# FFN2 with its weights held in the array in column halves, and the small matrix products split the same way

## The chip, the cores and the metric

One Trainium2 chip, all 8 cores. Each core computes one eighth of the tokens (64 of 512) of the last stages and, because attention needs them, all 512 tokens of the first ones; no core talks to another. The metric is the device time of the slowest core, in microseconds (us).

## The reference

One decoder layer in float32: model width 1024, 512 tokens, 256 memory tokens.

```
h = x + 1/2 * SwiGLU_1(RMSNorm(x))                     # 1024 -> 2 x 2816 -> 1024
h = h + W_out [ ConvGroup(n) || DiffAttnGroup(n) ]     # n = RMSNorm(h)
h = h + MemoryCrossAttention(RMSNorm(h), RMSNorm(mem)) # 4 heads, 256 memory tokens
h = h + 1/2 * SwiGLU_2(RMSNorm(h))                     # FFN2, the stage that is changed
y = RMSNorm_final(h)
```

with `swiglu(x) = (silu(x @ Wg) * (x @ Wu)) @ Wdown`. FFN2 multiplies the 64 tokens of a core by 1024 x 5632 and 2816 x 1024 weights, 34.6 MB in float32.

## The kernel before, in words

The weights come as a fixed list of tiles (`PLAN`), each 128 partitions x 2048 float32 (1 MB). SyncE issues the transfer of tile n as soon as the tile that had its buffer before has been used (`w_used`); TensorE (PE) walks through the same list in `use(kind, i, n)`. ScalarE (ACT) and VectorE (DVE) walk through it too, in their own `after(kind, i, n)`, and wait on semaphores. Nothing is scheduled automatically: the order on each engine is the order in which the code is written.

- **FFN1, keys, values** (`gu1`, `down1`, `k`, `v`, to about 461 us): each product is three fp32r products of 512 columns (L1201 to L1203). The change leaves them alone.
- **The later stages** (`out`, `xq`, `xk`, `xv`, `xo`, then `gu2` and `down2`) work on the core's own 64 tokens. `own_product` (L1208) holds 128 x 64 activations in the array and moves 512 columns of weights past them. With 64 columns held it fills half of the array, so the program sends even chunks to PSUM partitions 0 to 63 and odd ones to 64 to 127: the two halves of the array work side by side. The result is in *rows* (tokens on partitions), as two partial sums. ACT or DVE copies the bank to SBUF (`copy_rows`, L491 and L913), and `fold_rows` (L1220) turns it with four products, each holding a 128 x 128 block of the rows and moving the 64 columns of `fold_1`, which adds the two halves and brings the features back to partitions. 29 such turns stand in the program: 4 for `out` and `xq`, 8 for `xk`, 4 for `xv` and `xo`, 11 for `gu2`, 2 for `down2`.
- **Small products** of the attention hold 128 x 128 and move 64 to 256 columns: `fold_probs` (L1268), `attend` (L1283), `sum_over_partitions` (L1244), `x_scores` (L1310), `x_turn` (L1322), `mix` (L1332), the two turns of u and q (L1414, L1422), and the filler `keep_busy` (L1316).
- **FFN2**: 22 tiles `gu2` and 11 tiles `down2`. Two `gu2` tiles make one unit (gate and up of 256 features): 8 products of 512 columns, then, three tiles later, the turn of the unit, then DVE scales it (`scale_2`, L981), ACT takes its silu (L558) and DVE multiplies (`hidden_2`, L986). A `down2` tile is 256 rows of the weight and adds to all 1024 outputs; after the last one both banks are copied (L491, L913) and turned, DVE adds them to h (L920), and the final norm follows (squares L519, L936; sum L1244; root L523; L826; y L1165; store).

A float32 matmul of the program is two passes in the profile, each with its own weight load and its own matmul record: an L1208 product of 512 columns shows as two LDWEIGHTS and two MATMUL records.

Of the kernel before, what the change touches and what calls it, by code (L numbers as in the profile page):

```python
# [29 lines left out]
P = 128  # L30
# [38 lines left out]
UNITS += [("gu2", i) for i in range(FC // 2)] + [("down2", b) for b in range(2)]  # L69
UNIT = {unit: u for u, unit in enumerate(UNITS)}  # L70
UNITS_2 = FC // 2


def rows_bank(unit):

    kind, b = unit
    if kind == "xk":
        return b % 4
    if kind == "gu2":
        return (6, 7, 1)[b % 3]  # L80
    return {"q": 0, "out": 2, "xq": 4, "xv": 6, "xo": 2, "down2": 2}[kind] + b


def fold_bank(unit):

    kind, b = unit
    if kind == "xk":
        return 4 + b % 4
    if kind == "gu2":
        return 4 + b % 2  # L90
    return {"out": 0, "xq": 6, "xv": 0, "xo": 4, "down2": 4}[kind] + b
# [103 lines left out]
def hybrid_layer(nc, xT, memT, mem, positions, columns, constants, weights, out):  # L195
    base = (nc.sbuf_base + 63) // 64 * 64

    with ExitStack() as ctx:
# [121 lines left out]
        own_n_done = sem("own_n_done")  # L320
        q_copied, q_turned, q_evac, q_swapped, q_parts, q_done = map(sem, (
# [130 lines left out]
        def _(act):  # L452
# [107 lines left out]
            def ffn2_step(step, n):  # L560

                if step % 2 == 0:
                    half = step // 2
                    if 0 <= half - 1 < UNITS_2 and half % 2 == 1:
                        copy_rows("gu2", half - 1, n - 1)
                    if 0 <= half - 3 < UNITS_2:
                        gate_silu(half - 3)
                if step == 2 * UNITS_2 + 6:

                    load_table(ACT.Sqrt)  # L570

            def after(kind, i, n):
# [120 lines left out]
                elif kind == "gu2":  # L693
# [4 lines left out]
                    ffn2_step(i, n)  # L698
                elif kind == "down2":
                    ffn2_step(FC + i, n)  # L700
                    if i == FC // 2 - 1:
                        copy_rows("down2", 1, n)
                        own_square(2, 0)
                        own_square(2, 1)
                        own_root(2)
# [103 lines left out]
        def _(dve):  # L809
# [105 lines left out]
            def add_own(phase, b, factor):  # L915
                c0, unit = 4 * b, (("out", "xo", "down2")[phase], b)
                dve.wait_ge(folded, UNIT[unit] + 1)
                if phase == 0:
                    dve.wait_ge(own_copied, 1)
                dve.scalar_tensor_tensor(out=h_own[:, c0:c0 + 4, :], in0=folded_out(unit), scalar=factor,  # L920
# [55 lines left out]
            def scale_2(b):  # L976

                dve.wait_ge(folded, UNIT["gu2", b] + 1)
                if b >= 2:
                    dve.wait_ge(gu_hidden, b - 1)  # L980
                dve.tensor_tensor(gu[:, b % 2, :, :], folded_out(("gu2", b)), each(own_r[:, :], 4),  # L981
# [6 lines left out]

            def ffn2_step(step, n):

                half = step // 2
                if step % 2 == 0 and 0 <= half - 1 < UNITS_2 and half % 2 == 0:
                    copy_rows("gu2", half - 1, n - 1)
                if step % 2 == 1:
                    if 0 <= half - 2 < UNITS_2:
                        scale_2(half - 2)
                    if 0 <= half - 3 < UNITS_2:
                        hidden_2(half - 3)

            def after(kind, i, n):  # L1000
# [144 lines left out]
                elif kind == "gu2":  # L1145
# [6 lines left out]
                    ffn2_step(i, n)  # L1152
                elif kind == "down2":
                    ffn2_step(FC + i, n)
                    if i == FC // 2 - 1:
                        copy_rows("down2", 0, n)
                        add_own(2, 0, 0.5)
                        add_own(2, 1, 0.5)
                        own_reduce(2, 0)
                        own_reduce(2, 1)  # L1160
                        own_gain(2, 0)
# [27 lines left out]
        def _(pe):  # L1189
# [52 lines left out]
            def sum_over_partitions(dst, chunks):  # L1242
                for m, chunk in enumerate(chunks):
                    last = pe.matmul(dst, ones[:, :], chunk, start=m == 0, stop=m == len(chunks) - 1)  # L1244
# [19 lines left out]
            def fold_probs(h):  # L1264

                pe.wait_ge(fold_set, h + 1)
                for k in range(TT):
                    last = pe.matmul(bank[:, 4 + h, k * OWN:(k + 1) * OWN], probs[:, h, k * P:(k + 1) * P],  # L1268
                                     fold[:, h, :], start=True, stop=True)
                last.then_inc(turned, 1)  # L1270

            def attend(h):
# [4 lines left out]
                for k in range(TT):  # L1277
                    if h == 0:
                        if k % 2:
                            pe.wait_ge(v_dve, k // 2 + 1)  # L1280
                        else:
                            pe.wait_ge(v_act, k // 2 + 1)
                    last = pe.matmul(attended(h // 2)[:, h % 2 * OWN:(h % 2 + 1) * OWN], v[:, k, h * P:(h + 1) * P],  # L1283
                                     aT[:, h, k, :], start=k == 0, stop=k == TT - 1)
# [19 lines left out]
            def x_scores(p):  # L1304
# [4 lines left out]
                for c in range(DC):  # L1309
                    last = pe.matmul(bank[:, p, 0:M], xk[:, c, heads], memT_raw[:, c, :], start=c == 0, stop=c == DC - 1)  # L1310
# [6 lines left out]

            def x_turn(p):

                pe.wait_ge(xfold_set, p + 1)  # L1320
                for t in range(MT):
                    last = pe.matmul(bank[:, 6 + t, p * P:(p + 1) * P], xp[:, p, t * P:(t + 1) * P], xfold[:, p, :],  # L1322
                                     start=True, stop=True)
                last.then_inc(xp_turned, 1)

            def mix():
# [3 lines left out]
                for j in range(DC):  # L1330
                    for t in range(MT):
                        last = pe.matmul(bank[:, MIXED_BANK[j], 0:M], mem_raw[:, t, j * P:(j + 1) * P],  # L1332
                                         pT[:, t, :], start=t == 0, stop=t == MT - 1)
# [316 lines left out]
```

## Time and profile before

| what | value |
|---|---|
| runs shown | 623.89, 644.46, 643.13 us (median 643.13) |
| the profiled execution | 622.25 us, span 620.5 us |
| PE busy | 602.6 us, 97% |
| weight loads (PEld) | 443.0 us, 71% |
| DVE, ACT, POOL | 44%, 28%, 19% |
| HBM read | 105.38 MB, 170 GB/s over the span |

The cores' spans are 617.8 to 620.5 us. "PE" records are matmuls and "PEld" records are weight loads; both belong to TensorE. A record's length holds its way through the array, so the distance from one start to the next tells the pace, not the mean length. Stages by time: FFN1 to 384 us, keys and values to 462, the rest of attention and `out` to 475, cross attention to 538, FFN2 to the end. "Unit" in the text below is a pair of `gu2` tiles.

### The profile page before, as it was taken

Reading aid. Unit: us, or ns where it says so; the run is one execution under the profiler, and the core shown is the slowest. Engines: PE = TensorE matmul, PEld = TensorE weight load, DVE = VectorE, ACT = ScalarE, POOL = GpSimd, SP = SyncE. Lnnn points to the kernel's source line nnn. Section 1 sums busy time; section 2 is a strip of 40 time slices with the busy share of each in tenths; the row PEclk is TensorE's granted clock in tenths of the full one; section 3 lists DMA queues with packets and bytes.
Section 4 is the critical chain, followed back from the end, with each engine's and each line's share of the span. In section 5 each row is a group of like instructions: output and inputs, shape, how many; then the busy total and the mean of one; then the engine's idle time right before and its main releaser. Section 6 shows DMA issues by size and latency. Waiting matters only on the chain.

```text
span 620.5 us, 6659 instructions; the slowest of 8 cores (617.8 to 620.5 us)
## 1 busy us (share of the span) xinstructions
PE 602.6 (97%) x2800; PEld 443.0 (71%) x2800; DVE 273.2 (44%) x346; ACT 171.6 (28%) x232; POOL 116.3 (19%) x72
## 2 busy tenths in 40 slices
PE   6799999999999999999999999999999999999995
PEld 5578888888888888888888876488684587444432
DVE  4747564354434535353534437929423231211202
ACT  6444221222213122131232116720352231221011
POOL 4499993000000000000000004368000000000000
PEclk7889999999999999999999999999999999999998
DMA  7994131321314123131222314964699998999700
GB/s 226 321 335 168 68 136 68 100 105 69 135 69 133 71 88 116 69 135 35 91 80 83 120 68 169 309 207 149 213 323 324 343 345 288 324 342 345 250 2 17
DMA packets 18160, 106.08 MB, mean 171 GB/s; under 512 B 2769, under 2 KB 3921, under 8 KB 6098
## 3 DMA queue, kind: packets, MB, share of 16 engines
q1 hardware_dynamic: 18128, 105.65, 49.9%
q8 instruction: 22, 0.36, 0.2%
q14 instruction: 8, 0.07, 0.0%
q10 hardware_dynamic: 2, 0.00, 0.0%
HBM read 105.38 MB, written 0.26 MB: 170 GB/s over the span
## 4 chain that ended last, share of the span: by engine, by line
PE 94%; DVE 3%; DMA 1%; ACT 1%; issue 0%; SPq 0%; DVEq 0%; ACTq 0%
PE bank L1201 22%; PE bank L1202 21%; PE bank L1203 21%; PE bank L1208 16%; PE bank L1220 5%; PE bank L1238 2%; DVE n_lo L830 1%; PE bank L1310 1%; PE bank L1332 1%; DMA hT<-in_xT 1%; DVE w_lo L1173 1%; PE bank L1244 1%; PE bank L1316 1%; PE bank L1261 1%; PE bank L1268 1%; PE bank L1262 1%
## 5 line engine op out<-in xcount | busy, mean ns | idle before, releaser
L1201 PE MATMUL bank<-n_hi,w_hi 128*128 128x512 f32 x384 | 153.0, 398 | 7.4 <-DVE w_lo L1173 7.4
L1202 PE MATMUL bank<-n_lo,w_hi 128*128 128x512 f32 x384 | 151.6, 395 | 0.0
L1203 PE MATMUL bank<-n_hi,w_lo 128*128 128x512 f32 x384 | 151.3, 394 | 0.0
L814 DVE TENSOR_TENSOR w_lo<-w_raw,w_hi 128x2048 fp32r<-128x2048 f32 (+1 forms) x37 | 83.0, 2249 | 33.7 <-ACT w_hi L456 33.7
L1201 PEld LDWEIGHTS bank<-n_hi,w_hi 128*128 128x128 f32 x384 | 73.3, 191 | 24.5 <-issue 5.0
L456 ACT ACTIVATE w_hi<-w_raw 128x2048 fp32r<-128x2048 f32 (+1 forms) x37 | 68.6, 1860 | 71.6 <-PE bank L1203 67.1
L1203 PEld LDWEIGHTS bank<-n_hi,w_lo 128*128 128x128 f32 x384 | 73.4, 191 | 15.7
L1202 PEld LDWEIGHTS bank<-n_lo,w_hi 128*128 128x128 f32 x384 | 73.5, 191 | 15.4 <-issue 0.2
L1201 PE MATMUL bank<-h_hi,w_hi 128*128 128x512 f32 x176 | 68.6, 390 | 1.7 <-issue 1.7
L1202 PE MATMUL bank<-h_lo,w_hi 128*128 128x512 f32 x176 | 68.5, 389 | 0.0
L1203 PE MATMUL bank<-h_hi,w_lo 128*128 128x512 f32 x176 | 68.5, 389 | 0.0
L1208 PE MATMUL bank<-w_raw,op_a 128*64 128x512 f32 x240 | 56.1, 601 | 0.3 <-DVE op_a L903 0.2
L754 POOL COPY ss<-gate 128x512 f32<-128x512 f32 x1 | 0.6, 612 | 277.1 <-ACT gate L476 277.1
L1009 DVE TENSOR_TENSOR up<-bank,r_bc 128x512 f32<-128x512 f32 x22 | 15.2, 690 | 79.9 <-PE bank L1203 79.9
L1032 DVE SCALAR_TENSOR_TENSOR hT<-bank,hT 128x512 f32<-128x512 f32 x48 | 31.9, 686 | 31.4 <-PE bank L1203 31.4
L584 ACT ACTIVATE h_hi<-hf 128x512 fp32r<-128x512 f32 x22 | 13.9, 632 | 100.6 <-DVE hf L1012 100.6
L1220 PEld LDWEIGHTS bank<-const,rows 128*128 128x128 f32 x232 | 27.7, 191 | 19.2 <-issue 11.7
L1201 PEld LDWEIGHTS bank<-h_hi,w_hi 128*128 128x128 f32 x176 | 33.0, 188 | 9.2 <-issue 2.4
L1203 PEld LDWEIGHTS bank<-h_hi,w_lo 128*128 128x128 f32 x176 | 33.0, 188 | 6.9
L1202 PEld LDWEIGHTS bank<-h_lo,w_hi 128*128 128x128 f32 x176 | 33.0, 188 | 6.8
L1208 PEld LDWEIGHTS bank<-w_raw,op_a 128*64 128x64 f32 x240 | 15.6, 136 | 26.5 <-issue 25.3
L582 ACT ACTIVATE gate<-gate 128x512 f32<-128x512 f32 x22 | 13.9, 632 | 74.1 <-DVE gate L1007 74.1
(188 smaller groups left out, 615.5 us busy)
## 6 DMA issues: line engine op xcount, KB each, us to landing
w_raw<-in_weights SPq DMA_DIRECT2D x94, 1024.0 KB, 10.7
hT<-in_xT SPq DMA_DIRECT2D x4, 512.0 KB, 7.8
w_raw<-in_weights SPq DMA_DIRECT2D x4, 256.0 KB, 7.8
memT_raw<-in_memT SPq DMA_DIRECT2D x1, 1024.0 KB, 25.4
w_raw<-in_weights SPq DMA_DIRECT2D x2, 512.0 KB, 3.6
mem_raw<-in_mem SPq DMA_DIRECT2D x1, 1024.0 KB, 10.9
const<-in_constants SPq DMA_DIRECT2D x1, 416.5 KB, 14.4
out_yT<-y SPq DMA_DIRECT2D x1, 256.0 KB, 2.6
```

The source lines that it names most:

```text
L456: act.activation(w_hi[HI_SLOT[n]][:, 0:w], w_raw[RAW_SLOT[n]][:, 0:w], ACT.Copy).then_inc(w_hi_act, 1)
L582: act.activation(gate[:, i % 2, :], gate[:, i % 2, :], ACT.Silu).then_inc(silu_done, 1)
L584: act.activation(h_hi[:, i % H_SLOTS, :], hf[:, i % 2, :], ACT.Copy).then_inc(h_hi_done, 1)
L814: dve.tensor_tensor(w_lo[s][:, 0:w], w_raw[s][:, 0:w], w_hi[HI_SLOT[n]][:, 0:w].bitcast(F32), ALU.subtract).then_inc(w_lo_dve, 1)
L1009: dve.tensor_tensor(up[:, b, :], bank[:, 2 * b + 1, :], r_bc[:, :], ALU.mult).then_inc(up_scaled, 1)
L1032: dve.scalar_tensor_tensor(out=hT[:, c, :], in0=bank[:, 4 + j, :], scalar=0.5, in1=hT[:, c, :], op0=ALU.mult, op1=ALU.add).then_inc(hT_rea ...
L1201: pe.matmul(dst, w[0], x[0], start=first, stop=False)
L1202: pe.matmul(dst, w[0], x[1], start=False, stop=False)
L1203: return pe.matmul(dst, w[1], x[0], start=False, stop=last)
L1208: return pe.matmul(dst[half, :], x, w, start=c < 2, stop=c >= count - 2)
L1220: last = pe.matmul(bank[:, fold_bank((kind, b)), c * OWN:(c + 1) * OWN], rows[:, UNIT[kind, b] % 2, c * P:(c + 1) * P], fold_1, start=True ...
L1238: last = pe.matmul(bank[:, to, :], n_own[:, c, :], own_cols(n, k * 4 * P, 4 * P), start=c == 0, stop=c == DC - 1)
```

## The change

`halved(dst, w, x, start, stop)` is new: a product with 128 columns held becomes two with 64 held, one into PSUM partitions 0 to 63 and one into 64 to 127, with the same moving operand.

1. In FFN2 the weights are held (128 x 128 blocks, halved) and the 64 tokens move. A `gu2` tile now is one chunk of 128 gate and 128 up features with all 1024 rows: 16 halved products. The result stands in features on partitions at once, so the 11 + 2 copies of rows and their turns are gone, and DVE's `scale_2` reads the bank after the unit's second tile.
2. `down2` tiles are laid out by output chunk: the 176 blocks in the order (output chunk, row chunk), 16 to a tile. The first four chunks are complete in tile 5, and DVE and ACT work on them in tile 6, beside PE. The first 22 blocks already need all of `hid`.
3. The turns that stay, and the small products listed above, are halved in place.
4. The start of FFN2: tile 0's first half, the last turn of `xo`, tile 1's first half, and only then the second halves.

```diff
+        def gate_up_2(b):
+            if b == 0:
+                return bank[:, 4:8, 0:OWN]
+            return bank[:, 1 + (b - 1) % 3, 0:4 * OWN].rearrange("p (c q) -> p c q", c=4)
+        def ffn2_out(b):
+            return bank[:, 4 + b, 0:4 * OWN].rearrange("p (c q) -> p c q", c=4)
...
             def scale_2(b):
-                dve.wait_ge(folded, UNIT["gu2", b] + 1)
+                dve.wait_ge(w_used, AT["gu2", 2 * b + 1] + 1)
...
                 elif kind == "down2":
-                    ffn2_step(FC + i, n)
-                    if i == FC // 2 - 1:
-                        copy_rows("down2", 0, n)
+                    if i == 6:
                         add_own(2, 0, 0.5)
+                        own_reduce(2, 0)
+                        own_gain(2, 0)
+                    elif i == FC // 2 - 1:
                         add_own(2, 1, 0.5)
...
+            def halved(dst, w, x, start, stop):
+
+                pe.matmul(dst[0:OWN, :], w[:, 0:OWN], x, start=start, stop=stop)
+                return pe.matmul(dst[OWN:P, :], w[:, OWN:P], x, start=start, stop=stop)
+
             def fold_rows(kind, b):
                 rows_copied(kind, b)
                 for c in range(4):
-                    last = pe.matmul(bank[:, fold_bank((kind, b)), c * OWN:(c + 1) * OWN],
-                                     rows[:, UNIT[kind, b] % 2, c * P:(c + 1) * P], fold_1, start=True, stop=True)
+                    last = halved(bank[:, fold_bank((kind, b)), c * OWN:(c + 1) * OWN],
+                                  rows[:, UNIT[kind, b] % 2, c * P:(c + 1) * P], fold_1, True, True)
...
                 for c in range(DC):
-                    last = pe.matmul(bank[:, p, 0:M], xk[:, c, heads], memT_raw[:, c, :], start=c == 0, stop=c == DC - 1)
+                    last = halved(bank[:, p, 0:M], xk[:, c, heads], memT_raw[:, c, :], c == 0, c == DC - 1)
...
+            def gate_up_half(c, k0):
+                n = AT["gu2", c]
+                for j in range(2):
+                    for k in range(k0, k0 + 4):
+                        last = halved(gate_up_2(c // 2)[:, 2 * j + c % 2, :], own_cols(n, k * 2 * P + j * P, P),
+                                      op_a[:, k, :], k == 0, k == DC - 1)
+                return last
...
                 elif kind == "gu2":
-                    if i < 2:
-                        pe.wait_ge(own_gained, 2 + i + 1)
-                    if i >= 6 and i % 2 == 0:
-                        rows_copied("gu2", i // 2 - 3)
-                    own_tile(n, ("gu2", i // 2), i % 2, op_a,
-                             (lambda: fold_rows("xo", 1)) if i == 0 else None)
-                    if i == 1:
+                    if i == 0:
+                        pe.wait_ge(own_gained, 3)
+                        gate_up_half(0, 0)
+                        fold_rows("xo", 1)
+                    elif i == 1:
+                        gate_up_half(1, 0)
+                        pe.wait_ge(own_gained, 4)
+                        gate_up_half(0, 4).then_inc(w_used, 1)
+                        gate_up_half(1, 4).then_inc(w_used, 1)
                         own_sums(1)
-                    ffn2_fold(i)
+                    else:
+                        if i >= 8 and i % 2 == 0:
+                            pe.wait_ge(gu_scaled, i // 2 - 2)
+                        for j in range(2):
+                            for k in range(DC):
+                                last = halved(gate_up_2(i // 2)[:, 2 * j + i % 2, :], own_cols(n, k * 2 * P + j * P, P),
+                                              op_a[:, k, :], k == 0, k == DC - 1)
+                        last.then_inc(w_used, 1)
                 elif kind == "down2":
-                    pe.wait_ge(gu_hidden, i + 1)
-                    for b in range(2):
-                        for k in range(2):
-                            c = 2 * i + k
-                            last = own_product(bank[:, rows_bank(("down2", b)), :], c, hid[:, c, :],
-                                               own_cols(n, k * D + b * 4 * P, 4 * P), FC)
+                    for m in range(TILE // P):
+                        o, c = divmod(i * (TILE // P) + m, FC)
+                        if o == 0 and c % 2 == 0:
+                            pe.wait_ge(gu_hidden, c // 2 + 1)
+                        last = halved(ffn2_out(o // 4)[:, o % 4, :], own_cols(n, m * P, P), hid[:, c, :], c == 0,
+                                      c == FC - 1)
+                        if (o, c) == (3, FC - 1):
+                            last.then_inc(down_half, 1)
                     last.then_inc(w_used, 1)
-                    ffn2_fold(FC + i)
                     if i == FC // 2 - 1:
-                        fold_rows("down2", 0)
-                        fold_rows("down2", 1)
                         own_sums(2)
...
         elif kind == "gu2":
-            r0, c0 = c % 2 * D // 2, c // 2 * 2 * P
-            t = block_of(w["ffn2_w_gu"], r0, r0 + D // 2, (c0, c0 + 2 * P), (FF + c0, FF + c0 + 2 * P))
+            t = block_of(w["ffn2_w_gu"], 0, D, (c * P, (c + 1) * P), (FF + c * P, FF + (c + 1) * P))
...
         elif kind == "down2":
-            t = block_of(w["ffn2_w_down"], c * 2 * P, (c + 1) * 2 * P, (0, D))
+            parts = [divmod(c * (TILE // P) + m, FC) for m in range(TILE // P)]
+            t = np.concatenate([w["ffn2_w_down"][r * P:(r + 1) * P, o * P:(o + 1) * P] for o, r in parts], axis=1)
```

On PE, from the last `gu2` tiles into `down2`, before (`w_raw` with a number is a weight buffer; `xN` repeats a row):

```order
L1208 MATMUL bank<-w_raw_124,op_a 64x512 [waits rows_dve,w_landed14]
L1208 MATMUL bank<-w_raw_124,op_a 64x512 x3
L1220 MATMUL bank<-const,rows 128x64 [waits rows_act,gu_scaled]
L1220 MATMUL bank<-const,rows 128x64 x3
L1208 MATMUL bank<-w_raw_118,op_a 64x512 [waits w_landed8]
L1208 MATMUL bank<-w_raw_118,op_a 64x512 x3
L1208 MATMUL bank<-w_raw_110,hid 64x512 [waits gu_hidden,w_landed0]
L1208 MATMUL bank<-w_raw_110,hid 64x512 x3
```

And the same place of the changed program, where L1221 and L1222 are the two halves in `halved`:

```order
L1221 MATMUL bank<-op_a,w_raw_124 64x64 [waits gu_scaled,w_landed14]
L1222 MATMUL bank<-op_a,w_raw_124 64x64
...
L1221 MATMUL bank<-op_a,w_raw_118 64x64 [waits w_landed8]
L1222 MATMUL bank<-op_a,w_raw_118 64x64
...
L1221 MATMUL bank<-hid,w_raw_110 64x64 [waits gu_hidden,w_landed0]
L1222 MATMUL bank<-hid,w_raw_110 64x64
```

A tile was 4 matmuls of 512 columns and, every second tile, 4 of a turn. It now is 32 matmuls of 64 columns, the halves in turn, with no turn between.

The end of PE's program, before:

```order
L1208 MATMUL bank<-w_raw_122,hid 64x512 [waits gu_hidden,w_landed12]
L1208 MATMUL bank<-w_raw_122,hid 64x512 x3
L1220 MATMUL bank<-const,rows 128x64 [waits rows_dve]
L1220 MATMUL bank<-const,rows 128x64 x3
L1220 MATMUL bank<-const,rows 128x64 [waits rows_act]
L1244 MATMUL bank<-sq_parts,ones 128x64 [waits own_parts]
```

And now:

```order
L1221 MATMUL bank<-hid,w_raw_122 64x64 [waits w_landed12]
L1222 MATMUL bank<-hid,w_raw_122 64x64
...
L1221 MATMUL bank<-sq_parts,ones 64x64 [waits own_parts]
L1222 MATMUL bank<-sq_parts,ones 64x64
```

The two turns and the waits for copied rows are gone from the end; the sum of the final norm follows the last weight block at once.

## Rows read from the trace of the kernel before

**Rows 1.** The page: busy time of the engines, and the chain by engine.
```profile
PE 602.6 (97%) x2800; PEld 443.0 (71%) x2800; DVE 273.2 (44%) x346; ACT 171.6 (28%) x232; POOL 116.3 (19%) x72
PE 94%; DVE 3%; DMA 1%; ACT 1%; issue 0%; SPq 0%; DVEq 0%; ACTq 0%
```

**Rows 2.** Windows: stretch, PE, PEld, DVE, ACT, POOL, PE clock, DMA share, GB/s.
```profile
570.00:580.00 10.00, 10.00 (x54) 4.30 (x52) 1.94 (x5) 1.10 (x3) 0.00 (x0) 1.00 0.99 341
600.00:610.00 10.00, 10.00 (x48) 3.30 (x46) 0.00 (x0) 0.00 (x0) 0.00 (x0) 1.00 0.01 2
```

**Rows 3.** Groups by line from 500 us: busy us, mean ns; idle before, releaser.
```profile
L1220 PEld LDWEIGHTS bank<-const,rows 128*128 128x128 f32 x158 | 19.0, 191 | 13.5 <-issue 9.3 <-DVE rows L913 3.3 <-ACT rows L491 0.8
L1208 PEld LDWEIGHTS bank<-w_raw,op_a 128*64 128x64 f32 x176 | 11.6, 136 | 20.2 <-issue 19.5
...
L913 DVE COPY rows<-bank 128x512 f32<-128x512 f32 x9 | 6.2, 692 | 31.2 <-PE bank L1208 28.3 <-PE bank L1220 2.8
...
L981 DVE TENSOR_TENSOR gu<-bank,own_r 128x256 f32<-128x256 f32 x11 | 4.7, 425 | 34.4 <-PE bank L1220 34.4
L558 ACT ACTIVATE gu<-gu 128x128 f32<-128x128 f32 x11 | 3.4, 306 | 14.9 <-DVE gu L981 14.9
L986 DVE TENSOR_TENSOR hid<-gu 128x128 f32<-128x128 f32 x11 | 3.1, 283 | 0.2 <-ACT gu L558 0.2
```

**Rows 4.** Timeline (start, length, engine, line), one gate/up unit and the next turn.
```profile
577.25 1.10 PE L1220 MATMUL bank<-const,rows 128*128 128x64 f32 x8
578.29 3.65 PE L1208 MATMUL bank<-w_raw,op_a 128*64 128x512 f32 x16
581.87 1.10 PE L1220 MATMUL bank<-const,rows 128*128 128x64 f32 x8
```

**Rows 5.** Timeline of weight loads in `down2`.
```profile
596.76 0.20 PEld L1208 LDWEIGHTS bank<-w_raw,hid 128*64 128x64 f32 x4
...
603.68 0.14 PEld L1208 LDWEIGHTS bank<-w_raw,hid 128*64 128x64 f32 x2 [0.29 <-issue]
...
609.26 0.14 PEld L1208 LDWEIGHTS bank<-w_raw,hid 128*64 128x64 f32 x2 [0.29 <-issue]
```

**Rows 6.** Timeline of PE: turns in runs of 8, 16 and 32 records.
```profile
476.65 1.10 PE L1220 MATMUL bank<-const,rows 128*128 128x64 f32 x8
477.68 2.80 PE L1208 MATMUL bank<-w_raw,op_b 128*64 128x512 f32 x12
491.17 2.00 PE L1220 MATMUL bank<-const,rows 128*128 128x64 f32 x16
498.76 3.96 PE L1220 MATMUL bank<-const,rows 128*128 128x64 f32 x32
```

**Rows 7.** Timeline of PE: the start of FFN2.
```profile
538.60 1.08 PE L1208 MATMUL bank<-w_raw,op_a 128*64 128x512 f32 x4
...
540.64 3.08 PE L1208 MATMUL bank<-w_raw,op_a 128*64 128x512 f32 x12
```

**Rows 8.** Timeline: end of `down2`, copies, turns, second sum.
```profile
596.76 13.95 PE L1208 MATMUL bank<-w_raw,hid 128*64 128x512 f32 x64
...
610.76 0.60 ACT L491 ACTIVATE rows<-bank 128x512 f32<-128x512 f32 x1 [11.61 <-PE bank L1208]
...
613.55 0.42 DVE L920 SCALAR_TENSOR_TENSOR h_own<-bank,h_own 128x256 f32<-128x256 f32 x1 [0.47 <-PE bank L1220]
```

**Rows 9.** Timeline of PE: small products of the attention.
```profile
450.19 1.89 PE L1268 MATMUL bank<-fold,probs 128*128 128x64 f32 x16
...
463.02 3.12 PE L1283 MATMUL bank<-aT,v 128*128 128x64 f32 x26 [0.23 <-DVE v L898]
...
470.74 2.79 PE L1208 MATMUL bank<-w_raw,op_a 128*64 128x512 f32 x12 [0.22 <-DVE op_a L903]
```

**Rows 10.** Windows as in rows 2: the pause of the transfers and their end.
```profile
520.00:522.00 2.00, 2.00 (x15) 1.30 (x15) 0.48 (x1) 0.47 (x1) 0.00 (x0) 1.00 0.13 53
586.00:587.00 1.00, 1.00 (x9) 0.51 (x5) 0.00 (x0) 0.00 (x0) 0.00 (x0) 1.00 0.08 33
```

**Rows 11.** The page: the queue that fetches instructions (packets, MB, share).
```profile
q8 instruction: 22, 0.36, 0.2%
```

More of the change, by code:

```diff
@@ L88, in fold_bank @@
         return 4 + b % 4
-    if kind == "gu2":
-        return 4 + b % 2
-    return {"out": 0, "xq": 6, "xv": 0, "xo": 4, "down2": 4}[kind] + b
+    return {"out": 0, "xq": 6, "xv": 0, "xo": 0}[kind] + b
 MIXED_BANK = (6, 7, 2, 3, 4, 5, 0, 1)
@@ L1243, in sum_over_partitions @@
                 for m, chunk in enumerate(chunks):
-                    last = pe.matmul(dst, ones[:, :], chunk, start=m == 0, stop=m == len(chunks) - 1)
+                    last = halved(dst, ones, chunk, m == 0, m == len(chunks) - 1)
                 return last
@@ L1267, in fold_probs @@
                 for k in range(TT):
-                    last = pe.matmul(bank[:, 4 + h, k * OWN:(k + 1) * OWN], probs[:, h, k * P:(k + 1) * P],
-                                     fold[:, h, :], start=True, stop=True)
+                    last = halved(bank[:, 4 + h, k * OWN:(k + 1) * OWN], probs[:, h, k * P:(k + 1) * P],
+                                  fold[:, h, :], True, True)
                 last.then_inc(turned, 1)
@@ L1282, in attend @@
                             pe.wait_ge(v_act, k // 2 + 1)
-                    last = pe.matmul(attended(h // 2)[:, h % 2 * OWN:(h % 2 + 1) * OWN], v[:, k, h * P:(h + 1) * P],
-                                     aT[:, h, k, :], start=k == 0, stop=k == TT - 1)
+                    last = halved(attended(h // 2)[:, h % 2 * OWN:(h % 2 + 1) * OWN], v[:, k, h * P:(h + 1) * P],
+                                  aT[:, h, k, :], k == 0, k == TT - 1)
                 last.then_inc(pv_done, 1)
@@ L1316, in keep_busy, with keep_halves_busy @@
                     pe.matmul(bank[:, to, 0:P], ones[:, :], ones[:, :], start=True, stop=True)
+            def keep_halves_busy(times, to):
+                for _ in range(times):
+                    halved(bank[:, to, 0:P], ones, ones[:, :], True, True)
             def x_turn(p):
@@ L1321, in x_turn @@
                 for t in range(MT):
-                    last = pe.matmul(bank[:, 6 + t, p * P:(p + 1) * P], xp[:, p, t * P:(t + 1) * P], xfold[:, p, :],
-                                     start=True, stop=True)
+                    last = halved(bank[:, 6 + t, p * P:(p + 1) * P], xp[:, p, t * P:(t + 1) * P], xfold[:, p, :],
+                                  True, True)
                 last.then_inc(xp_turned, 1)
@@ L1421, in use @@
                             for h in range(HEADS):
-                                turn = pe.matmul(bank[:, 0, h * OWN:(h + 1) * OWN], q_rows[:, h * P:(h + 1) * P], fold_1,
-                                                 start=True, stop=True)
+                                turn = halved(bank[:, 0, h * OWN:(h + 1) * OWN], q_rows[:, h * P:(h + 1) * P], fold_1,
+                                              True, True)
                             turn.then_inc(q_turned, 1)
```

84 lines of the change are left out of this document (38 added, 46 removed).

## The prediction

> **What bounds the kernel now.** I read the busy shares and the chain first: PE is busy 97% of the span and is 94% of the chain that ends last [rows 1]. So what shortens PE's own stream shortens the kernel, unless something late takes its place. The windows show that the granted clock is 1.00 (its upper level, 2.4 GHz) in FFN2, and that the transfers, at 341 GB/s from 570 to 580 us, are idle from 600 on [rows 2]: at the end the weights wait for PE, not PE for weights. The timeline of a gate/up unit then gives its price: a turn starts at 577.25, the 16 records of the next unit at 578.29, the next turn at 581.87. That is 4.62 us per unit of 32 weight blocks (128 x 128), 1.04 for the turn and 3.58 for the products [rows 4].
>
> **The two paces.** In the 512-column form two records, one for each half of the array, pass every 0.429 us: from 603.68 to 609.26 there are 13 steps [rows 5]. That is 0.107 us per 128 x 128 block, set by the moving columns. 16 records at this pace are 3.43 us, so each stretch between turns carries 0.15 more for the change of form, and the turn itself 1.04: the block costs 4.62 / 32 = 0.144 us all told. A turn's product holds 128 columns and moves 64. A run of 32 records (16 products) lasts 3.96 us and one of 8 lasts 1.10: 24 more records cost 2.86, 0.119 each, 0.24 per product. Alone, 8 records take 1.03 to the next start, 0.26 per product [rows 6]. Moving 64 columns at the pace above is 0.054 per pass; so the weight load, not the matmul, sets this 0.119.
>
> **What a halved product costs.** The trace has no product with both operands small in halves, so I bound it. Per pass two loads of 64 columns and two matmuls of 64 columns are due. Below: if the loads hide, the moving columns remain, 0.107 per product [rows 5]. Above: if the halves do not overlap, four loads at half of a full load's 0.119 are 0.24 [rows 6], no gain over a whole product. The nearest row is the start of a run of 64-column loads, where four loads, two for each half, occupy 0.20 us [rows 5]. One such load lasts 0.136 on average [rows 3], so the second pair starts within 0.06 of the first. Two passes are 0.12. A load of 64 columns is also 0.055 shorter than one of 128 (136 against 191 ns, [rows 3]), half a load's pace again. I take half of what a turn's product takes, between 0.12 (in long runs) and 0.13 (alone) [rows 6]: **0.125 us**. Both ends stay for the range.
>
> The Trainium skill, "TensorE: Matmul & The Clock Gate", section "The mechanism", says that a weight load overlaps a running matmul only when their row groups differ, or goes to the background buffer. In the 512-column form, where all products share their row group, the loads start every 0.429 us inside matmuls that never pause [rows 5], so the background buffer serves here; had load and matmul to take turns, a product would be 2 x (0.06 + 0.054) = 0.23.
>
> **The sum, part by part.**
>
> *FFN2's products.* Before, 538.60 [rows 7] to 610.76 [rows 8]: 72.16 us. After: 22 x 16 + 11 x 16 = 528 halved products x 0.125 = 66.0; the last `xo` turn, 4 x 0.125 = 0.5; the norm's sum, 2 x 0.125 = 0.25. The wait for `own_gained` inside the second tile stays: the 12 records from 540.64 to the sum take 3.0 against 2.57, of which 0.15 is the change of form [rows 7]. The new order puts 8 products (1.0 us) before that wait; the turn's add and gain take about as long, so I leave 0.1. Sum 66.85, **gain 5.3**. All of it is on PE's path.
>
> *What PE may newly wait for here.* `scale_2` now starts at the unit's second tile; a unit lasts 32 x 0.125 = 4.0 us and scale, silu and product are 0.42 + 0.31 + 0.28 on DVE and ACT [rows 3], and banks are reused after three units: no wait. At the seam `down2` needs chunk 20 of `hid` after 20 products, 2.5 us, against a chain of about 1.4: no wait either, 1 us to spare. The 13 removed copies of rows lie on ACT and DVE, beside PE: nothing, except at the end.
>
> *The end.* Before, PE stops at 610.76 and the second add of h starts at 613.55, after copy and turn [rows 8]. After, it starts when the last product ends; the first half has been added, squared and summed in tile 6, under PE. **Gain 2.8.** From that add to the store nothing else on the chain changes (square, reduce, sum, root, inverse, y): 6.95 us.
>
> *Turns that stay, 403 to 538 us.* Seven stand alone: 1.03 and 0.15 for the change of form become 0.5; 0.68 x 7 = 4.8. Two of the `xk` turns run as 16 records (2.00 long, 1.93 to the next start, [rows 6]): 1.07 each with the change of form, 2.1. The last run of 32 records, 3.8, shrinks to about 2.3, not 2.0: the third and fourth group must wait for ACT's and DVE's copies (0.60 [rows 8] and 0.69 [rows 3]), which were hidden by a longer turn; 1.5. Sum **8.4**.
>
> *Attention.* `fold_probs`, twice 16 records of about 1.8 us [rows 9], in halves 1.0, but now with a change of form among fp32r products (0.15): 1.3. `attend`: 26 records at 0.114 after the wait for v at 463.02 [rows 9]: 3.0 becomes 1.6; the wait for v stays. Of this 1.4 I give back 0.4: at 470.74 PE already waits 0.22 for DVE's `op_a` [rows 9], whose chain starts at the head sums and is not shortened. 1.0. The norm sums of the convolution, the heads and the tokens are some 14 whole products; by halves they give 0.12 each, 1.7, less 1.0 for seven changes of form: 0.7. The turns of u and q, two short runs among fp32r products, I set at nothing. Sum **3.0**.
>
> *256 columns.* In `x_scores` and `mix` the moving columns take 0.214 per record at the pace of rows 5, more than a load's 0.119 [rows 6]: the array was full, and only changes of form go, three or four times 0.15: **0.5**. `keep_busy` is cover for the softmax between; its halving counts nothing.
>
> Total 5.3 + 2.8 + 8.4 + 3.0 + 0.5 = 20.0. The sum is made against the profiled execution's own 622.25 us (1.75 around its span of 620.5): **602 us**. The runs shown lie at 623.89, 643.13 and 644.46, so that execution stands 0.3% under the lowest and 3.2% under the median.
>
> **The transfers.** They end by 587 us [rows 10]. By the sum above the last tile's 16 products start at 620.5 - 20.0 - 6.95 - 2.0 = 591.6 on the span's clock. So 5 us are left, and a little more as the pause at 520 us (53 GB/s for 2 us, [rows 10]) shrinks when PE frees buffers earlier. Transfers set a floor, not the forecast.
>
> **Rivals.**
>
> 1. *The halves overlap in full, or nearly* (my forecast): 0.107 to 0.135 per product. All halved 64-column products are 528 + about 110, so 0.01 is 6.4 us. 0.107 would give 591, but the last weights hold it at 587 + 2 + 6.95 + 1.75 = 597 or, with the pause gone, 595. 0.135 gives 609.
>
> 2. *Partial overlap*: 0.14 to 0.175 per product. At 0.156 the gain is gone (638 x 0.031 = 20): 612 to 634, near 621. For it: turns of one shape already vary between 0.119 per record in a long run and 0.129 alone [rows 6], so short operations do not hold one pace.
>
> 3. *Slower: PE cannot be fed.* A halved product is four loads and four matmuls, 8 instructions in 0.125 us, 64 per us. The densest run of the trace is rows 6's 32 pairs in 3.96 us, 16 per us, and that run could draw on what had been queued. In FFN2 the old form issues 48 in 4.62 us. If every load and matmul pair costs 0.06 at the issuing end, or the halves serialise in the array, a product is 0.24 and the time 602 + 638 x 0.115 = 675. It is slower by 2% from 0.177 on. Instructions are fetched in 22 packets of 16 KB [rows 11]; 528 products need 264 KB more or less at once, a packet per 4 us, while the weights fill the DMA engines, and a packet that comes late stops PE. Against it: four 64-column loads with their matmuls between them did start within 0.07 us [rows 5], so neither array nor decoder is slow in a short burst.
>
> The Trainium skill, "TensorE: Matmul & The Clock Gate", section "Wait — 56ns, not 53.3ns?", says that a matmul decoded by the sequencer's software takes about 62 ns, and that without that decoding starts are never closer than about 25 ns. By the first, a product's four matmuls are about 0.25 us and this rival holds; by the second, 0.10, and it does not. No row here sustains enough short matmuls to tell which applies.
>
> 4. *The change is hidden*: waits for DVE, ACT or weights eat the gain in the middle stages. Only the 8.4 and 3.0 are exposed to it; with both halved, 608. It lies inside the first range.
>
> **How the numbers follow.** Forecast (1 and 4) 0.50, at 602. Partial overlap 0.20, nearly all of it within 2% (610 to 635, about what a measurement of this kernel can tell from no change). Fed too slowly 0.30, of which a third between 635 and 650 and the rest towards 675. So faster 0.50, same 0.21, slower 0.29. Range: 594 (the floor of the transfers) to 650, which leaves the dear end of rival 3 out, 0.2. The likeliest case alone is 595 to 610. The runs shown are 3.3% apart among themselves; a spread like that above 602 ends at 622 and is within the range.
>
> **What would show each step.** In FFN2 64-column matmul records at four per 0.12 to 0.13 us, two at a time, and tiles every 2.0 us; PEld busy over 80% there. No L491 or L913 copies after `xo`. The second add within 0.1 us of PE's last product, the end 7 us later. Isolated turns of 0.5 us. The last weights landing some us before their use. **Wrong** would be: records of one half at a time; PE idle or slow with "issue" behind it and loads not back to back; a gap every 256 instructions; a wait of PE for `w_landed` in `down2`; or a clock below 1.00 in FFN2.

## The result and the profile after

The changed kernel's time is 628.88 us in the median of its 20 runs against 624.68 for before. The ratio is 1.0067, with a 95% interval of 1.0044 to 1.0089: slower by two thirds of a per cent. (In some executions of either kernel the cores of a die show a lower granted clock and the time is some per cent longer; the ratios here leave these out, the medians do not.) The profiled execution took 626.99 us, its span on the slowest core 625.1, against 622.25 and 620.5 before: 4.6 us more of span, where 20 us less were forecast.

The page of after, in the lines that answer to [rows 1, 11]:

```profile
PE 587.0 (94%) x4890; PEld 467.2 (75%) x4890; DVE 266.7 (43%) x340; ACT 168.3 (27%) x225; POOL 115.9 (19%) x72
PE 91%; issue 4%; DVE 3%; DMA 2%; ACT 0%; SPq 0%; ACTq 0%
q8 instruction: 38, 0.62, 0.4%
```

PE is busy 15.6 us less than before and yet ends later. A new item stands in the chain, "issue" at 4%: time in which PE waited for nothing that the profile shows. And the instruction queue fetched 38 packets instead of 22 [rows 11]; 0.62 MB / 38 is 16 KB each, in both kernels.

Where the time went, by stage:

| stretch | before | after | difference |
|---|---|---|---|
| start to the first FFN2 product | 538.60 | 527.07 | -11.5 |
| FFN2 to PE's last weight product | 72.2 | 91.3 | +19.2 |
| from there to the end | 9.7 | 6.7 | -3.0 |

So two of the forecast's three stages came out as worked out (11.9 and 2.8 were expected). All of the miss is in FFN2. The timeline of PE in FFN2, its rows with more than 0.3 us of idle time in front (start, length; the bracket is the idle time and what ended it):

```profile
535.00 0.26 PE L1221 MATMUL bank<-op_a,w_raw 128*64 128x64 f32 x1 [3.66 <-issue]
541.74 0.22 PE L1221 MATMUL bank<-op_a,w_raw 128*64 128x64 f32 x1 [0.34 <-issue]
548.21 0.22 PE L1221 MATMUL bank<-op_a,w_raw 128*64 128x64 f32 x1 [2.52 <-issue]
554.68 0.22 PE L1221 MATMUL bank<-op_a,w_raw 128*64 128x64 f32 x1 [2.52 <-issue]
562.35 0.37 PE L1221 MATMUL bank<-op_a,w_raw 128*64 128x64 f32 x1 [3.72 <-issue]
569.54 0.22 PE L1221 MATMUL bank<-op_a,w_raw 128*64 128x64 f32 x1 [0.81 <-issue]
576.68 0.27 PE L1221 MATMUL bank<-op_a,w_raw 128*64 128x64 f32 x1 [3.19 <-issue]
584.15 0.22 PE L1222 MATMUL bank<-op_a,w_raw 128*64 128x64 f32 x1 [1.98 <-issue]
```

Eight pauses, 18.7 us in all, at a beat of 6.5 to 7.7 us, and none after 584.15. Now one beat, four microseconds in which PE's clock was low, four in which it was not, and the end of the transfers (windows; columns as in [rows 2]):

```profile
548.21:554.68 6.47, 3.95 (x128) 3.81 (x128) 0.62 (x2) 0.31 (x1) 0.00 (x0) 1.00 1.00 336
536.00:540.00 4.00, 4.00 (x82) 4.00 (x80) 0.98 (x2) 1.91 (x3) 0.00 (x0) 0.50 0.97 342
591.00:595.00 4.00, 4.00 (x144) 4.00 (x142) 0.65 (x3) 0.48 (x2) 0.00 (x0) 1.00 0.02 4
586.00:587.00 1.00, 1.00 (x25) 1.00 (x23) 0.00 (x0) 0.00 (x0) 0.00 (x0) 0.50 0.06 25
```

From one pause to the next there are 128 matmuls and 128 weight loads: 256 instructions, one packet of the instruction queue. They take 3.95 us and PE gets them every 6.47, as long as the transfers run at 336 GB/s. After 587 the transfers are over, PE makes 144 records in 4 us without a break, and `down2`'s 176 products, from 597.6 to 618.1, take 20.5 us: 0.117 each. Around some of the pauses the granted clock fell to 0.50 of full, the lower of its two levels (1.2 GHz), for some microseconds; there PE made 82 records in 4 us.

The blocks can be seen in the instruction queue itself. The first row below is that queue in the changed kernel from 530 to 540 us, the second in e3 (the run without transfers, below) in the same stretch: packets, MB, time as a share of 16 engines.

```profile
q8 instruction: 2, 0.03, 1.2%
q8 instruction: 3, 0.05, 1.9%
```

In windows of 0.25 us, exactly one packet stands before each pause's end: in those that begin at 532.75, 539.00, 545.50, 552.25, 559.75, 567.00, 574.00 and 581.00, each 2.2 to 3.2 us before PE goes on. Once the transfers are over they come at 585.25, 589.50, 593.25 and 597.00, as fast as PE uses them. In the kernel before they stand near 529.5, 554.0 and 578.0 in this stage, 24 us apart. So the pauses are waits for instruction blocks.

This gives the account of FFN2: 358 halved products at 0.117 in the gate/up part are 41.9 us, but it took 70.5 (527.07 to 597.6). Of the 28.6 too many 18.7 are pauses. The blocks that began at 535.00, 562.35 and 576.68 lasted 6.4, 6.4 and 5.5 us instead of 3.95, which is 6.4 us for the lower clock; with the 3.4 us at 0.50 after 584.8 it is about 8 (estimate). The 2 that remain are for the most part the last record before each pause, which counts as busy for 0.2 us although nothing follows it.

### The profile page after: what moved, and what is told of

Read it like the earlier page. It is cut to its first block, busy times and chain, and to the rows that moved or that the text cites. A ratio compares the mean times of both kernels' runs of the same rounds, so it can differ in the third digit from the quotient of the medians.

```text
span 625.1 us, 10794 instructions; the slowest of 8 cores (619.1 to 625.1 us)
## 1 busy us (share of the span) xinstructions
PE 587.0 (94%) x4890; PEld 467.2 (75%) x4890; DVE 266.7 (43%) x340; ACT 168.3 (27%) x225; POOL 115.9 (19%) x72
## 4 chain that ended last, share of the span: by engine, by line
PE 91%; issue 4%; DVE 3%; DMA 2%; ACT 0%; SPq 0%; ACTq 0%
PE bank L1203 22%; PE bank L1205 21%; PE bank L1204 21%; PE bank L1221 13%; PE bank L1210 5%; PE bank L1222 4%; PE bank L1245 2%; DMA hT<-in_xT 2%; DVE n_lo L827 1%; PE bank L1268 1%; PE bank L1269 1%; DVE w_lo L1175 1%; DVE o_r L823 0%; PE bank L1258 0%; PE bank L1264 0%
## 5 line engine op out<-in xcount | busy, mean ns | idle before, releaser
L461 ACT ACTIVATE w_hi<-w_raw 128x2048 fp32r<-128x2048 f32 (+1 forms) x37 | 68.6, 1860 | 72.2 <-PE bank L1205 68.1
L1221 PE MATMUL bank<-op_a,w_raw 128*64 128x64 f32 x704 | 51.1, 243 | 17.0 <-issue 16.8
L1221 PEld LDWEIGHTS bank<-op_a,w_raw 128*64 128x64 f32 x704 | 49.8, 158 | 11.5 <-issue 11.3
L1222 PEld LDWEIGHTS bank<-op_a,w_raw 128*64 128x64 f32 x704 | 49.8, 158 | 9.5 <-issue 9.5
L1222 PE MATMUL bank<-op_a,w_raw 128*64 128x64 f32 x704 | 51.3, 244 | 2.0 <-issue 2.0
```

The costliest lines, as they stand in the source:

```text
L461: act.activation(w_hi[HI_SLOT[n]][:, 0:w], w_raw[RAW_SLOT[n]][:, 0:w], ACT.Copy).then_inc(w_hi_act, 1)
L1221: pe.matmul(dst[0:OWN, :], w[:, 0:OWN], x, start=start, stop=stop)
L1222: return pe.matmul(dst[OWN:P, :], w[:, OWN:P], x, start=start, stop=stop)
```

## The experiments

**Theory A**: a block of 256 PE instructions comes from HBM through the DMA engines, and takes about 6.5 us while these are full of weights; the old form of FFN2 uses a block in 25 us, the new one in 3.7. **Theory B**: short halved products are slow or interrupted for a reason of their own. **Theory C**: PE waits for weights that have not landed.

### e1 and e9: everything halved except FFN2's own products

FFN2 as before, `halved` in `fold_rows` and the small products as in the change:

```diff
--- the kernel before
+++ e1
             def fold_rows(kind, b):
-                    last = pe.matmul(bank[:, fold_bank((kind, b)), c * OWN:(c + 1) * OWN], ...
+                    last = halved(bank[:, fold_bank((kind, b)), c * OWN:(c + 1) * OWN], ...
...  (and so in sum_over_partitions, fold_probs, attend, x_scores, x_turn, mix, the turns of u and q)
```

> FFN2 in the form of before (activations held, 512 columns of weights moving, down tiles as before); the turns and small products halved, as in the change. Theory A (instruction blocks come too slowly while the weight transfers fill the DMA engines, 256 instructions per 6.5 us, and FFN2's 68 instructions per us outrun that; the halving itself works): FFN2 now needs 64 instructions per 3.9 us, 16 per us, so no pause. The change started FFN2 11.5 us earlier than before (527.07 against 538.60) and that stays; each of the 11 units goes from 4.62 to 3.43 + 0.47 = 3.9 us (7.9 in all), the two last turns give 1.1. 622.3 - 11.5 - 7.9 - 1.1 = 602 us, bounded below by the weights' landing at 597. Theory B (short halved products cost more in this stage for a reason of their own, array, power or clock): the 11 turns of FFN2 would show it too, at more than 0.13 us per product, and the time would be over 610.

> The kernel of e1 again, for an interval: its first timing gave 600.2 and 600.6 us against 623.2 of before. Theory A (halving works, the new FFN2 is held up by instruction fetch): 0.963 to 0.966 of before, about 600 us. No theory that charges the halving itself allows less than 610.

Measured: 600.16 us in the profiled execution of e1; in e9, the same kernel timed again, 0.9656 of before, interval 0.9628 to 0.9684, from three executions against two. It is faster by 3.4%. In FFN2 PE never waits for "issue". One gate/up unit in its timeline, from one run of 512-column products to the next:

```profile
544.47 3.63 PE L1208 MATMUL bank<-w_raw,op_a 128*64 128x512 f32 x16
547.91 0.22 PE L1219 MATMUL bank<-const,rows 128*64 128x64 f32 x1
```

The unit's products start at 544.47 and its turn at 547.91: 3.44 us, 16 times 0.215. The 0.15 us for the change of form [rows 4] is gone, as turn and products now both hold 64 columns. The run before it started at 540.57, so a unit takes 3.90 us against 4.62: 0.122 per weight block. The new form's 0.117 could therefore save at most 0.16 us more per unit, 2 us in all, even if it were fed. This speaks against theory B: the 12 turns that run in FFN2 beside the transfers, 192 halved records in runs of 16, keep their full pace. Long dense runs are left to e3.

### e3: the changed kernel without transfers in FFN2

Thirty of FFN2's 33 tiles are moved only in 16 of their 2048 columns; gate/up tiles 11 to 13 come whole. PE runs the same instructions on whatever the buffers hold, so this kernel's result is not the layer's.

```diff
-                sp.dma_start(w_raw[s][:, 0:width(n)], weights[n][:, 0:width(n)]).then_inc(w_landed[s], 16)
+                cols = width(n) if n < AT["gu2", 0] or n in (AT["gu2", 11], AT["gu2", 12], AT["gu2", 13]) else 16
+                sp.dma_start(w_raw[s][:, 0:cols], weights[n][:, 0:cols]).then_inc(w_landed[s], 16)
```

> The changed kernel with 30 of the 33 FFN2 tiles transferred only in 16 of 2048 columns, so FFN2 computes with what lies in the buffers; gate/up tiles 11 to 13 come whole. Theory A: with the DMA engines nearly idle in FFN2 no pause, clock 1.00, FFN2 in 530 x 0.117 = 62 us + 0.5 instead of 91.3: 627 - 29 = 598 us, earlier still if the transfers before it are relieved. Theory B: the pauses and the slow clock stay, FFN2 near 91 us, 627. Theory C (PE waits for weights that have not landed, although the profile says issue): also no pause; e4 tells it from A.

Measured: 598.24 us. Its groups by tile, all gate/up and all `down2` records of one half (count, shortest/median/longest, first and last start), and a window:

```profile
L1222 PE MATMUL bank<-op_a,w_raw x704: 222/222/270, 525.8 to 568.5; 128*64 128x64 f32 x176
L1222 PE MATMUL bank<-hid,w_raw x352: 222/222/270, 568.5 to 589.2; 128*64 128x64 f32 x176
530.00:540.00 10.00, 10.00 (x350) 10.00 (x348) 2.22 (x6) 2.53 (x5) 0.00 (x0) 1.00 0.07 10
```

The same instructions without the bytes: FFN2 takes 63.5 us instead of 91.3, its gate/up part 42.7 instead of 70.5, with no pause and, in the window, the clock at 1.00. Theory B is refuted: the array, the decoding and the order of the products can do what the forecast asked of them. The transfers beside them are what costs 28 us.

### e4: the changed kernel with ten transfers more

```diff
+            last_held = [n for n in range(N_TILES) if n not in RAW_BEFORE]
+            for n in last_held[:10]:
+                sp.wait_ge(w_used, n + 1)
+                sp.dma_start(w_raw[RAW_SLOT[n]][:, :], weights[n][:, :]).then_inc(again, 16)
             sp.wait_ge(y_done, 1)
```

> The changed kernel with ten more transfers of 1 MB at the end of the queue: the tiles gate/up 11 to 20 are loaded a second time into their own buffers once they have been used, nobody waits for them but the end. They keep the DMA engines full to about 617 us. Theory A: down2, which took 20.6 us with the engines idle, now needs 1408 instructions = 5.5 blocks at one per 6.5 to 7 us: 36 to 40 us, with pauses of 2 to 4 us and a slower clock; time 645 to 650 us. Theory C (weights late): its weights landed before, so down2 stays at 20.6 and the time within 632 (the store of y may come some us later behind the extra transfers). Theory B: down2 stays at 20.6.

Measured: 640.21 us, less than the 645 to 650 expected. From 580 us on the granted clock read 0.81 at most here, so only the pauses are compared. They go on where the changed kernel had none, and end with the transfers (two of them, then the windows around the end):

```profile
589.20 0.29 PE L1228 MATMUL bank<-op_a,w_raw 128*64 128x64 f32 x1 [2.99 <-issue]
610.77 0.29 PE L1227 MATMUL bank<-hid,w_raw 128*64 128x64 f32 x1 [1.36 <-issue]
605.00:610.00 5.00, 4.41 (x103) 4.26 (x101) 0.92 (x3) 0.31 (x1) 0.00 (x0) 0.66 0.99 342
615.00:620.00 5.00, 4.94 (x148) 4.79 (x146) 0.27 (x1) 0.00 (x0) 0.00 (x0) 0.81 0.01 3
```

No instruction waits for the ten extra transfers but the last one of the program, and the real weights were issued before them in the same queue. So theory C falls: PE cannot have waited for weights there. My number for `down2` (36 to 40 us) missed, since the longer gate/up part pushed it to 604.8, mostly behind the traffic, which ended at 612 and not at 617; it took 26.6 us.

### e2: the new form for down2 alone

Gate and up as in e1; `down2` as in the change, but its tiles begin with output chunks 0 and 4 for hidden chunks 0 to 19, since the last two units are turned late:

```diff
+BLOCKS = [(o, c) for o in (0, 4) for c in range(FC - 2)] + [(o, c) for o in (0, 4) for c in (FC - 2, FC - 1)]
+BLOCKS += [(o, c) for o in (1, 2, 3, 5, 6, 7) for c in range(FC)]
...
-                            last = own_product(bank[:, rows_bank(("down2", b)), :], c, hid[:, c, :], ...
+                        last = halved(ffn2_out(o // 4)[:, o % 4, :], own_cols(n, m * P, P), hid[:, c, :], c == 0, ...
```

> As e1, and down2 in the halved, weights-held form with its tiles laid out by output chunk (first the blocks of output chunks 0 and 4 that need hidden chunks 0 to 19); gate and up stay in the form of before. Theory A: down2 runs when the transfers are over (after about 580 us), so its 1408 instructions arrive in time: 176 x 0.117 = 20.5 us and no copies and turns behind it, against 18.9 + 2.9 in e1's form with halved turns at 1.7. 0.6 to 1.5 us below e1, about 601, unless the last weights (597 floor) hold both. Theory B: over 610, as e1.

Measured: 605.95 us, 0.9714 of before (0.9686 to 0.9742): 3.5% better than the changed kernel, but 5 us worse than e1. My step "the transfers are over by then" was wrong: with a faster PE in front `down2` starts at 570.0, and the transfers still end near 583. In between PE pauses twice, on every core:

```profile
577.08 0.24 PE L1244 MATMUL bank<-hid,w_raw 128*64 128x64 f32 x1 [2.73 <-issue]
584.07 0.22 PE L1245 MATMUL bank<-hid,w_raw 128*64 128x64 f32 x1 [1.52 <-issue]
575.00:580.00 5.00, 2.92 (x57) 2.95 (x59) 0.00 (x0) 0.00 (x0) 0.00 (x0) 0.72 0.99 344
```

The two are 7.0 us apart on this core, and the clock drops after the first. `down2` takes 27.3 us instead of 20.5.

### e5, e6 and e8: can the blocks be made to come sooner?

e5 stores FFN2's tiles in HBM so that each row of 8 KB is moved as four packets of 2 KB. e6 lets at most two tiles be under way. e8 is e2 with e5's packets.

```diff
e5:
+                    sp.dma_start(w_raw[s][:, :].rearrange("p (q c) -> p q c", q=4),
+                                 weights[n].rearrange("(q a) (b c) -> (a b) q c", q=4, b=4)).then_inc(w_landed[s], 16)
e6:
+                if n >= AT["gu2", 0]:
+                    sp.wait_ge(w_landed[RAW_SLOT[n - 2]], 16 * RAW_TURN[n - 2])
```

> The changed kernel with FFN2's tiles stored in HBM so that each 8 KB row of a tile is four packets of 2 KB; bytes, order and waits are the same. With 8 KB packets an instruction block of 256 came every 6.5 us. Theory A1 (a block's fetch stands in line behind a number of packets in the DMA engine that serves it): with packets of a quarter the wait falls to about 2 us, below the 3.7 us in which 256 instructions are used; no pause, clock 1.00, near 600 us. Theory A2 (it stands behind bytes, or the engine's bandwidth is shared by time): blocks still every 6.5 us, about 627.

> The changed kernel, but SyncE issues an FFN2 tile only when the tile two before it has landed, so at most two transfers are under way instead of four to seven. Theory A1 and A2 alike: if the line that the fetch stands in is inside the engine and shorter than two tiles (128 KB per engine, 6 us), nothing changes: blocks every 6.5 us, about 627. Theory A3 (the line is the whole backlog of issued tiles, 14 us from issue to landing in the median): the wait shrinks by more than half and the pauses with it, 600 to 610 us, if the transfers keep their 335 GB/s.

> e2 (small products halved, down2 in the new form, gate and up in the old one) with packets of 2 KB in FFN2. Theory A1: e2's two pauses of 2.7 and 1.5 us in down2, which lay before the end of the transfers at 583 us, and the slow clock after the first go: about 598 us. Theory A2: 606 as e2.

The profiled executions took 635.45 (e5), 633.90 (e6) and 616.74 us (e8), with mean clocks of 0.943, 0.946 and 0.957 on their slowest cores, so they are not set against 627 and 606. Read are core 4 of e5 (span 623.6, clock 0.976) and core 2 of e6 (625.3, clock 0.989). Three of their nine and ten pauses:

```profile
546.24 0.22 PE L1225 MATMUL bank<-op_a,w_raw 128*64 128x64 f32 x1 [1.70 <-issue]
552.98 0.27 PE L1225 MATMUL bank<-op_a,w_raw 128*64 128x64 f32 x1 [2.80 <-issue]
559.82 0.27 PE L1225 MATMUL bank<-op_a,w_raw 128*64 128x64 f32 x1 [1.57 <-issue]
```

```profile
538.30 0.22 PE L1223 MATMUL bank<-op_a,w_raw 128*64 128x64 f32 x1 [2.79 <-issue]
545.32 0.22 PE L1223 MATMUL bank<-op_a,w_raw 128*64 128x64 f32 x1 [3.07 <-issue]
552.34 0.22 PE L1223 MATMUL bank<-op_a,w_raw 128*64 128x64 f32 x1 [1.52 <-issue]
```

The three shown of e5 are 6.7 and 6.8 us apart, the three of e6 7.0; all of them lie 6.6 to 8.1 us apart with small packets (e5) and 6.3 to 7.2 with two tiles under way (e6). In e8 five of the eight cores have three pauses, where e2 had two on each. Theories A1 and A3, a line of packets or of issued tiles, are refuted. That leaves A2, a place behind bytes or a share of the busy engine, which is only not refuted. e6 also does not keep 335 GB/s (300 to 319 from 530 to 590).

The rows of the instruction queue narrow it. Two packets in 10 us at 1.2% of 16 engines are 0.96 us for each beside the weights; three at 1.9% are 1.0 us without them, in e3. So the packet itself is not stretched by the traffic, and its transfer is about 1 of the 6.5 us. The rest of the beat lies before the packet starts and between its end and PE's next instruction; what it is spent on stays open.

### e7 and e11: FFN2 of the change alone

`whole` calls the matmul with 128 columns held wherever the change has `halved` outside FFN2.

> The changed FFN2 alone: the turns before it and the small products hold 128 columns as before. The 11.5 us that the changed kernel gained before FFN2 should be gone, FFN2 stays at about 91 us, perhaps 5 less since it starts later against the same end of the transfers (each block fetched after their end costs 3.7 instead of 6.5 us). 622.3 + 19 - 3 - 5 = 633 us, 640 if the pauses do not shrink.

> The kernel of e7 again, timed: all its cores ran at a lower clock there. The changed FFN2 with everything before it as before. Starting near 538, with the transfers over at about 586: in 48 us of FFN2 before their end some 7 blocks of 256 instructions come, at 6.7 us each, then the other 9.5 at 3.75: 48 + 36 = 84 us, and 1 to 3 us of slow clock, against 72.2: 622.3 + 12 - 2.8 + 2 = 633 us, 1.02 of before. Without a tie to the transfers (theory B) it would be 622 + 19 + 0 = 641.

e7 took 641.25 us in its one execution, with a mean clock of 0.947 to 0.956 on its cores, where 633 to 640 were expected. e11, the same kernel, took 635.82 us at the shortest, with clocks of 0.960 to 0.984, against 621.84 for before's shortest beside it; 633 were expected. There is no ratio with an interval. On cores 2 and 3 of e11's profile, whose clock was 0.989 and 0.987, the spans are 624.7 and 621.7, and FFN2 starts at 535.3 and 532.7 and takes 82 us on both (here core 2):

```profile
L1221 PE MATMUL bank<-op_a,w_raw x704: 216/222/366, 535.3 to 597.0; 128*64 128x64 f32 x176
L1221 PE MATMUL bank<-hid,w_raw x352: 222/222/222, 597.0 to 617.5; 128*64 128x64 f32 x176
```

That is near the expected 84, and here is the surprise of it: these cores end hardly later than those of the changed kernel (619.1 to 625.1). But the cores of one execution of the changed kernel start FFN2 up to 4.3 us apart (522.8 to 527.1), so a fair pair is needed: core 3 of e11 begins `attend` at 456.1 and core 2 of the changed kernel at 455.8. The changed one starts FFN2 at 522.8 against 532.7, 9.9 us sooner, and needs 89.5 us for it against 82.0. Its span is only 2.6 us shorter, 619.1 against 621.7. A start that is earlier against the same end of the transfers buys only blocks at the slow beat. Most of what is gained in front of FFN2 is lost in it.

### e10: only the turns halved

As e1, but only `fold_rows` is halved.

> Of e1 only the 29 turns (fold_rows) are halved; attention's and the norms' small products, x_scores, x_turn, mix and keep_busy hold 128 columns as before. By the terms of the prediction the turns give 8.4 before FFN2 and 7.9 + 1.1 in it: 17.4 of e1's 22 to 23, so 605 us. If the halving of the attention's products gives nothing because waits take it back (rival 4), 600 to 601 as e1.

Measured: 604.9 us in the profiled execution, 0.9718 of before (0.9676 to 0.9759, two executions against two). By the ratios the turns give 17.5 us and e9's kernel 21.4, so the attention's and norms' products give the other 4, and rival 4 (waits take them back) is refuted.

## Why the prediction was wrong, point by point

- **What bounds the kernel** (PE's own stream): right for before, and for e1 after it. It stopped being true in the changed FFN2, which instruction supply bounds.
- **The price of a halved product**, 0.125 us from bounds of 0.107 and 0.24: it is 0.117, in FFN2 without traffic (e3), in `down2` and in e1's turns. The two halves start 0.01 us apart. Two passes of 0.058 are half of a turn's product in a long run [rows 6]. The half load's pace, read off the start of a run of loads [rows 5], was the right row.
- **FFN2's products, 66.85 us: the step that failed.** At 0.117 they are 63.5 with what lies between (e3). They took 91.3. The part "What PE may newly wait for here" went through DVE, ACT, the banks and the weights, and found no wait; the instruction stream was not on that list. It stood in rival 3, with its size (264 KB, a packet per 4 us while the weights fill the engines), at a chance of 0.30 shared with two causes that e3 refutes. Its price there, 0.24 per product throughout, was not worked out from the fetch; it would have had to be a beat of blocks up to the end of the transfers and full pace after it.
- **The sign against**: [rows 11] holds only the number of packets of before, one in 28 us on average. No row of before shows a block fetched in a hurry, so the 6.5 us could not be read, but the need could: 3.7 us per block against 25. The time that the blocks now needed beside full transfers was put at nothing in the sum, without a row that showed it.
- **The transfers as a floor** only for the last tile: they cost long before they were late. That the DMA engines are idle after 587 us [rows 10] was slack for weights only; PE's instructions and clock paid in the 60 us before.
- **The clock**: "a clock below 1.00 in FFN2" stood among the signs that would prove the forecast wrong, without a price. It cost about 8 of the 28.6 us.
- **The turns and small products**: 8.4 + 3.0 + 0.5 expected, 11.5 measured, right in sum. **The end**: 2.8 expected, 3.0 measured, right.
- **Rival 2's outcome, rival 3's mechanism**: the time fell into the band of partial overlap (612 to 634, within 2%), but the overlap was full. That the time lies inside the range (594 to 650) is luck: the rivals had widened it, and rival 3, whose mechanism it was, stood at 635 and above.

The Trainium skill, "Runtime: NRT & Kernel Launch", section "Instruction fetch mechanics", says that instructions are refilled in blocks of 16 KiB, 256 instructions, by a DMA queue of the sequencer's own, and that the cost of crossing a block is mostly hidden. The traces agree on the block (256 instructions between pauses, 16 KB a packet) and contradict "hidden" here: 18.7 us of pauses.

The rule quoted in the prediction from "TensorE: Matmul & The Clock Gate", about 62 ns per matmul decoded in software, would make a halved product's four matmuls 0.25 us (an estimate from the page's figure). The measured 0.117 in e3 and `down2`, 0.029 per matmul with its load, shows that this rule does not apply to these runs. The section's other floor, about 25 ns from one start to the next, lies below that mean, but single records come closer: the two halves of `down2`'s first product start at 597.65 and 597.66.

## What to carry to other kernels

Before a product is split into more and shorter instructions, count instructions per microsecond and ask what else the DMA engines do in that stretch: here PE got one block of 256 per 6.5 us at best beside full-rate weight transfers, 39 instructions per us, and without them the 68 per us that it wanted. Split where instructions are few (e1: 16 per us in FFN2, 3.4% gained), keep long moving operands where weights stream, and do not count on moving work earlier against a stream whose end stays put. A pause of a few microseconds on TensorE can also cost clock after it, as four of the eight did here, so price it at more than its length.

## What the runs showed of the hardware

- Two matmuls of 64 held columns with the same moving operand run side by side: 0.058 us per pass for both halves, 0.117 per float32 product of 128 x 128 by 64 (whole: 0.24 to 0.26).
- Sixteen records of the 512-column form between turns took 3.58 us when the turns held 128 columns and 3.44 when they held 64: 0.14 us for the change of form and back.
- Blocks of 256 PE instructions came every 6.5 to 7.7 us beside transfers at 335 GB/s; neither packets of 2 KB (6.6 to 8.1) nor fewer tiles under way (6.3 to 7.2) changed that much. The packet of a block took about 1 us with and without the transfers. Where the rest goes is open.
- The granted clock was at 0.50 in four stretches of FFN2: two of 6.8 us that began in the pauses of 3.7 us, and two of 3.4 us that began 1.3 and 0.7 us after those of 3.2 and 2.0; around the pauses of 2.5 us that ended at 548 and 554 it stayed at 1.00.
